# An encoder layer on eight cores: the memory attention moved into the projection stage, tanh in place of SiLU for the z part, output weights and row tables fetched in the joined stage, half steps regrouped

### Which function is being tuned?

```
h    = rms_norm(x, norm_pre_w)
proj = h @ w_in[l]
aq, ak, av, bqkv, ba, bb, mq, z = split(proj)     # widths 1024,256,256,1536,8,8,512,2048
y_a  = axial_gqa_attention(rope(norm(aq)), rope(norm(ak)), av)      # 8 heads, 2 kv heads, 4096 x 4096
y_b  = rms_norm(bidir_gated_deltanet(conv_silu(bqkv), ba, bb))      # 4 heads, 2 directions, chunks of 64
mk, mv = split(rms_norm(mem, mem_norm_w) @ w_mem_kv)                # 4 heads, 256 memory tokens
y_m  = softmax(mq @ mk.T * 128**-0.5) @ mv
mix  = concatenate([y_a, y_b, y_m]) * silu(z)
out  = x + rms_norm(mix @ w_out, norm_post_w)
```

### Which lines change?

- The memory attention moves into stage_proj: the norm, transposes and weights of the memory into and behind the B part, and the 32 blocks between the z tiles, one for every three z tiles from tile 16 (function m_block). Each block now makes its mq tile itself (8 matmuls on hT) from weights held in preb[0]; mqT_s is gone, and so is stage_mem. Reciprocal and product stay on DVE.
- The z tiles are evacuated with tanh on ScalarE and then (tanh + 1) times the projection on DVE, with the weights halved by npreh: silu(z) = (tanh(z/2) + 1) * z/2. They rotate over 3 PSUM banks, not 4.
- w_out is loaded (4 times 2 MB, on POOL's queue) and cast in 16 pieces by POOL in every second step of the joined stage (WS = 2); stage_out begins with the weights in place.
- The half steps of a block go in groups of four: key tiles n to n + 3 with j = 0, then the same with j = 1. normalise follows the last half step of each j, which is now the fifth from the end and the last.
- SP issues load_gr one step earlier (s + 3 at phase 4) and load_eg at phase 0, not 7.

```diff
-        groups = [1536 + 512 * i for i in range(3)] + [3088] + [3600 + 512 * i for i in range(4)]
+        groups = [(w_in_v, 1536 + 512 * i, npre) for i in range(3)] + [(w_mem_v, 512 * i, nmem) for i in range(2)]
+        groups += [(w_in_v, 3088, npre)] + [(w_in_v, 3600 + 512 * i, npreh) for i in range(4)]
+        wdst = lambda g: wm if g == 5 else wbf[g % 2]
-        w_free = {2: (b_mm, 4 * NB), 3: (b_mm, 8 * NB), 4: (b_mm, 12 * NB), 5: (z_mm, 4 * NB), 6: (z_mm, 8 * NB), 7: (z_mm, 12 * NB)}
+        w_free = {2: (b_mm, 4 * NB), 3: (b_mm, 8 * NB), 4: (b_mm, 12 * NB), 5: (b_cv, 11 * NB), 6: (m_kmm, 6), 7: (m_kmm, 4), 8: (z_mm, 4 * NB), 9: (z_mm, 8 * NB)}
+        MB0, NMB = 16, 4 * NB
+        def m_block(s, k):
+            n = s - MB0 - k
+            return n // 3 if n >= 0 and n % 3 == 0 and n // 3 < NMB else -1
```

PE behind the B part:

```diff
+            pe.wait_ge(m_ht, 2)
+            pe.wait_ge(w_bf, 4)
+            for h in range(4):
+                if h >= 2:
+                    pe.wait_ge(m_kv, h - 1)
+                for kc in range(8):
+                    i = pe.matmul(ps[:, 6 + h % 2, 0:256], wbf[1][:, kc, hs(h)], hmT[:, kc, :], start=(kc == 0), stop=(kc == 7))
+                i.then_inc(m_kmm, 1)
+            pe.wait_ge(w_bf, 5)
+            for kt in range(2):
+                pe.wait_ge(m_kv, 3 + kt)
+                for kc in range(8):
+                    i = pe.matmul(ps[:, 6 + kt, :], hmT[:, kc, hs(kt)], wbf[0][:, kc, :], start=(kc == 0), stop=(kc == 7))
+                i.then_inc(m_kmm, 1)
```

PE in the z loop, after the 8 matmuls of z tile s:

```diff
+                b = m_block(s, 0)
+                if b >= 0:
+                    h, tb = b // NB, b % NB
+                    if b >= 1:
+                        pe.wait_ge(m_q, b)
+                    for kc in range(8):
+                        i = pe.matmul(ps[:, 3, :], wm[:, kc, hs(h)], hT[:, kc, tb * 512:(tb + 1) * 512], start=(kc == 0), stop=(kc == 7))
+                    i.then_inc(m_mm, 1)
+                b = m_block(s, 1)
+                if b >= 0:
+                    pe.wait_ge(m_q, b + 1)
...
+                    for kt in range(2):
+                        pe.matmul(ps[:, 4 + kt, :], mkT[:, b // NB, hs(kt)], mq[b % 2][:], start=True, stop=True).then_inc(m_s, 1)
+                b = m_block(s, 2)
+                if b >= 0:
+                    if b >= 1:
+                        pe.wait_ge(m_y, b)
+                    for kt in range(2):
+                        pe.wait_ge(m_p, 2 * b + kt + 1)
+                        pe.matmul(ps[:, 6, :], mvp[:, kt, b // NB, :], pT[2 * (b % 2) + kt][:], start=(kt == 0), stop=(kt == 1))
+                        pe.matmul(ps[:, 7, :], c.onesb[:], pT[2 * (b % 2) + kt][:], start=(kt == 0), stop=(kt == 1)).then_inc(m_o, 1)
```

ACT in the z loop:

```diff
-                act.activation(out=fst[s % 4][:], in_=ps[:, s % 4, :], func=AF.Copy if s < 4 * NB else AF.Silu).then_inc(z_f, 1)
+                    act.activation(out=th[s % 4][:], in_=ps[:, s % 3, :], func=AF.Tanh).then_inc(z_th, 1)
```

DVE in the z loop:

```diff
+                    dve.scalar_tensor_tensor(out=fst[s % 4][:], in0=th[s % 4][:], scalar=1.0, in1=ps[:, s % 3, :],
+                                             op0=ALU.add, op1=ALU.mult).then_inc(z_f, 1)
+                b = m_block(s, 2)
+                if b >= 0:
+                    dve.wait_ge(m_o, 2 * b + 2)
+                    dve.reciprocal(rec[:], ps[:, 7, :]).then_inc(m_rec, 1)
+                    dve.wait_ge(m_rec, b + 1)
+                    if b >= 2:
+                        dve.wait_ge(m_out[b % 2], 16 * (b // 2))
+                    dve.tensor_tensor(yst[b % 2][:], ps[:, 6, :], rec[:], ALU.mult).then_inc(m_y, 1)
```

In stage_main:

```diff
+        G = 4
+        order = [(n + k, j) for n in range(0, NT, G) for j in range(2) for k in range(G)]
+        last = [max(i for i, (n, j) in enumerate(order) if j == half_step) for half_step in range(2)]
...
+            load_gr(2)
             for s in range(NCH + 2):
                 for k in range(14):
+                    if k == 0 and s + 1 < NCH:
+                        load_eg(s + 1)
                     if k == 1 and s + 2 < NCH:
                         load_bq(s + 2)
-                    if k == 4 and s + 2 < NCH:
-                        load_gr(s + 2)
-                    if k == 7 and s + 1 < NCH:
-                        load_eg(s + 1)
+                    if k == 4 and s + 3 < NCH:
+                        load_gr(s + 3)
...
+            def load_wo(k):
+                if k >= 1:
+                    pool.wait_ge(w_cast, 4 * k)
+                pool.dma_start(out=wos[:], in_=w_out_v[:, 4 * k:4 * k + 4, :]).then_inc(w_load, 16)
+
+            def cast_wo(k):
+                if k % 4 == 0:
+                    pool.wait_ge(w_load, 16 * (k // 4 + 1 + 1))
+                if 8 <= k < 12:
+                    pool.tensor_tensor(c.wo[:, k, :], wos[:, k % 4, :], dwt[:, 0].to_broadcast([128, 1024]), ALU.mult).then_inc(w_cast, 1)
+                else:
+                    pool.tensor_copy(c.wo[:, k, :], wos[:, k % 4, :]).then_inc(w_cast, 1)
+            pool.dma_start(out=dwt[:, 0, :], in_=c.dw_d).then_inc(w_load, 16)
+            load_wo(0)
...
+                if s % WS == WS - 1 and s // WS < 16:
+                    cast_wo(s // WS)
+                    if s // WS % 4 == 3 and s // WS < 15:
+                        load_wo(s // WS // 4 + 1)
...
-                dve.wait_ge(a_o, (b + 1) * HB - 1 + j)
+                dve.wait_ge(a_o, b * HB + last[j] + 1)
```

In stage_out:

```diff
-            pe.wait_ge(o_wc, 4)
```

More of the change, by code:

```diff
@@ L499, in pool_program @@
                 if g >= 2 and 0 <= part < 4:
+                    if g == 3 and part == 0:
+                        pool.wait_ge(gt_in, 64)
                     cast_w(g, part, 4)
@@ L525, in sp_program @@
                 sp.wait_ge(f_out[i], 16 * ((NBC + ZS) // 4))
+            for i in range(2):
+                sp.wait_ge(m_out[i], 16 * (NMB // 2))
         def gate_pe():
@@ L631, in pe_program @@
-                if s >= 4:
-                    pe.wait_ge(z_f, s - 3)
-                else:
-                    pe.wait_ge(b_fv, NBC - NQK)
-                for kc in range(8):
-                    i = pe.matmul(ps[:, s % 4, :], wbf[g % 2][:, kc, hs(cl)], hT[:, kc, tb * 512:(tb + 1) * 512],
-                                  start=(kc == 0), stop=(kc == 7))
-                i.then_inc(z_mm, 1)
-        def act_program():
+                if s < ZS:
+                    g, cl, ct, tb = z_tile(s)
+                    if tb == 0 and cl == 0:
+                        pe.wait_ge(w_bf, g + 1)
+                    if s >= 3:
+                        pe.wait_ge(z_f, s - 2)
+                    else:
+                        pe.wait_ge(b_fv, NBC - NQK)
+                    for kc in range(8):
+                        i = pe.matmul(ps[:, s % 3, :], wbf[g % 2][:, kc, hs(cl)], hT[:, kc, tb * 512:(tb + 1) * 512],
+                                      start=(kc == 0), stop=(kc == 7))
+                    i.then_inc(z_mm, 1)
@@ L641, in act_program @@
             for s in range(2, NBC + 4):
                 v, e = s - 2, s - 4
+                if s == NQK + 8:
+                    for t in range(2):
+                        act.wait_ge(m_tr, t + 1)
+                        act.copy(hmT[:, :, hs(t)], c.psb(6 + t).rearrange("p (k t) -> p k t", k=8)).then_inc(m_ht, 1)
                 f, h = v % 4, e % 4
@@ L1345, in dve_program @@
             for hh in range(NH):
-                if hh % HB >= HB - 2:
-                    normalise(hh // HB, hh % 2)
+                if hh % HB in last:
+                    normalise(hh // HB, last.index(hh % HB))
                 for k in range(phases(hh)):
@@ L1662, in build_nc @@
             stage_proj(c, hT, wst, wbf)
+        c.wo = c.tile(top, "wo", [128, 16, 1024], BF16)
         stage_main(c)
-        stage_mem(c)
         stage_out(c)
```

290 lines of the change are left out of this document (114 added, 176 removed).

### What did one profiled run look like?

The page is one execution under the profiler, slowest core; times in us unless marked ns, Lnnn a source line. Parts: engine busy times, 40 slices in busy tenths (PEclk is TensorE's granted clock), DMA queues, the critical chain, the costliest instruction groups (busy, mean ns, idle before and its releaser), DMA issues. The chain is left out here.

```text
span 3237.3 us, 97109 instructions; the slowest of 8 cores (3183.0 to 3237.3 us)
## 1 busy us (share of the span) xinstructions
PE 2732.7 (84%) x36370; PEld 1763.9 (54%) x36478; DVE 1553.0 (48%) x2522; ACT 1747.4 (54%) x4052; POOL 1115.2 (34%) x1012
## 2 busy tenths in 40 slices
PE   3788799999995999898999999999899994417887
PEld 1344444444443777676777777777677772103443
DVE  2565355520002555555556655665556664941222
ACT  2555377733333676666677666777677762201111
POOL 4555534300102333323333334443334332113333
PEclk9777688999997999999999999999999997758899
DMA  6443311223225222322222222222222312255665
GB/s 188 131 115 95 82 37 64 76 82 103 77 77 105 42 39 44 44 41 42 45 43 46 44 46 50 47 50 47 45 48 49 56 29 93 62 184 181 212 208 179
DMA packets 392804, 262.63 MB, mean 81 GB/s; under 512 B 257280, under 2 KB 363408, under 8 KB 392096
## 3 DMA queue, kind: packets, MB, share of 16 engines
q1 hardware_dynamic: 376832, 199.13, 26.3%
q0 software_dynamic: 15520, 57.27, 5.2%
HBM read 176.37 MB, written 79.95 MB: 79 GB/s over the span
## 5 line engine op out<-in xcount | busy, mean ns | idle before, releaser
L1317 ACT ACTIVATE sb_pT<-ps 128x384 bf16<-128x384 f32 (+1 forms) x2816 | 1137.9, 487 | 431.1 <-PE ps L1287 426.0
L1287 PE MATMUL ps<-sb_qt,sb_kT 128*128 128x384 bf16 (+1 forms) x2816 | 917.2, 328 | 99.2 <-ACT sb_pT L1317 72.8
L1304 PE MATMUL ps<-sb_vp,sb_pT 128*128 128x129 bf16 x8192 | 932.4, 222 | 43.3 <-DVE sb_rec L1341 20.7
L1304 PEld LDWEIGHTS ps<-sb_vp,sb_pT 128*128 128x128 bf16 x8192 | 699.8, 99 | 234.0 <-issue 71.6
L1287 PEld LDWEIGHTS ps<-sb_qt,sb_kT 128*128 128x128 bf16 x2816 | 276.4, 98 | 170.7 <-issue 114.2
L1233 POOL TENSOR_TENSOR sb_Sp<-sb_St,sb_EDC 128x512 f32<-128x512 f32 x126 | 140.6, 1116 | 574.7 <-DVE sb_St L1063 574.7
L636 PE MATMUL ps<-sb_hT,sb_wbf 128*128 128x512 bf16 x1254 | 275.4, 379 | 2.3 <-ACT sb_fst L653 0.9
L1036 DVE TENSOR_TENSOR sb_NI<-ps,sb_msk 128x256 f32<-128x256 f32 x256 | 108.6, 424 | 305.2 <-PE ps L925 304.8
L1037 DVE COPY sb_W<-ps 128x768 f32<-128x768 f32 x256 | 242.7, 948 | 0.0
L636 PEld LDWEIGHTS ps<-sb_hT,sb_wbf 128*128 128x128 bf16 x1280 | 125.1, 98 | 152.2 <-issue 1.8
L601 PE MATMUL ps<-sb_hT,sb_wbf 128*128 128x512 bf16 x753 | 199.4, 410 | 6.5 <-PEq L421 5.3
(11 more groups left out here) (203 smaller groups left out, 4221.0 us busy)
## 6 DMA issues: line engine op xcount, KB each, us to landing
sb_xt<-x SPq DMA_DIRECT2D x64, 512.0 KB, 5.1
sb_BQ<-bT_s SPq DMA_DIRECT2D x128, 192.0 KB, 4.4
sb_wst<-w_in POOLq DMA_DIRECT2D x11, 2048.0 KB, 13.2
szT_s<-sb_fst SPq DMA_DIRECT2D x128, 128.0 KB, 1.9
sb_EG<-grow_s SPq DMA_DIRECT2D x128, 128.0 KB, 4.6
sb_sz<-szT_s SPq DMA_DIRECT2D x8, 2048.0 KB, 9.5
out<-sb_yt POOLq DMA_DIRECT2D x32, 512.0 KB, 6.1
bT_s<-sb_fst SPq DMA_DIRECT2D x96, 128.0 KB, 1.9
```

Source lines behind the costliest of these rows:

```text
L1287: pe.matmul(ps[:, hh % 3, 0:w * 128], kT[:, g, n * 128:(n + 1) * 128], qt[b % 2][:, j * w * 128:(j + 1) * w * 128], start=True, stop=True) ...
L1304: i = pe.matmul(acc(j, a), pT[hh % NP][:, hs(a)], vp[:, kt, g, 0:129], start=(kt == 0 and a == 0), stop=(kt == NT - 1 and a == w - 1))
L1317: act.activation(out=pT[hh % NP][:, 0:w], in_=ps[:, hh % 3, 0:w], func=AF.Exp, scale=SCALE).then_inc(a_p, 1)
```

### What were the times without the change?

| | us |
|---|---|
| median of 3 runs (3200.73 to 3213.0) | 3203.33 |
| profiled execution, its time | 3238.81 |
| profiled execution, span of its slowest core (core 2) | 3237.3 |
| spans of the eight cores | 3183.0 to 3237.3 |
| PE, ACT, DVE, POOL busy, of the span of core 2 | 84%, 54%, 48%, 34% |

### What happened to the run time?

Change in run time: -6.8%.

The changed kernel takes 2988.93 us (median of 4 runs, 2978.92 to 3003.55) where the kernel before, beside it on the chip, takes 3208.16 (4 runs, 3200.73 to 3215.31). The ratio is 0.932, with a 95% interval of 0.927 to 0.937: 219 us less, 6.8%. The prediction was 2954 us, 249 less. The time is inside its range; the gain was 30 us too large.

What follows compares the result with a forecast made beforehand. PE was taken to set the z part and joined stage, DVE's reciprocals the memory stage. Terms -180, +41.7, +27.5, +2.5, -80, -32, +6, -35 sum to -249: 3203 to 2954 us, range 2905 to 3030.

Steps and rivals of the forecast that it cites:

- Memory stage and output start: Memory stage gone, -180 us; output stage's first w_out matmul earlier, -38, with +3 for queued y loads, -35.
- z part: Z loop: 192 added matmuls at 0.217 us cost +41.7 us, PE staying the bound and DVE's reciprocal hidden.
- the rival of the table loads: Z part: two 1.28 us loads a round between tanh and exp cost 32 to 82 us, say 3000; chance 0.06.
- the rule on die-wide throttling: Clock rival: joined stage at 0.81 costs +367 us, z part +75, time 3300 or more; chance 0.03.
- Change-over and start of the main part: B to z: +24.5 us for POOL's casts, +2 lower clock, +1 last evacuation; joined stage's start +6.
- The weights' load: Joined stage's start: first 2 MB w_out load shares DMA engines with kT, v and first BQ, +6 us (0 to 13).
- B part: B part: two DVE scalings for the memory could hold PE's next copies, 0 to 2.8 us, taken +2.5.
- Half steps in fours: Joined stage: PE's 35.5 us of waits for normalise go, taken as 32 us less (15 to 36).
- Row tables: Joined stage: GR and EG loaded earlier end ScalarE's decay waits, 80 us less (60 to 100).
- "stall moves" rival: Joined stage: POOL comes late with casts, EG or squares; half the 80 or none gained, say 3015; chance 0.12.
- so nothing new is held: Joined stage: load_eg moved ahead of load_bq(s + 2), whose wait is the same, holds nothing new, nor does store_y.

Runs made afterwards that it cites:

- experiment 3: Changed kernel with w_out loaded and cast in the output stage again, as before; no ratio interval, two quickest runs 3019.59 and 3023.49 us.
- experiment 11: Changed kernel with first z group cast before mq's, nmem on its own semaphore, first output weights requested later; ratio to the kernel before 0.934.
- experiments 8: Kernel before with only GR loaded one step earlier, EG left at phase 7; ratio to the kernel before 0.986.
- experiment 7: Changed kernel with EG back at phase 7, GR still one step earlier; ratio to the kernel before 0.927.
- experiments 1: Kernel before with both row-table moves alone, GR one step earlier and EG at phase 0; ratio to the kernel before 0.994.
- 4 to 7: Changed kernel with SP paced 16 half steps behind scores (0.927); paced closely (0.941); closely, BQ at phase 5, GR at 9 (0.928); unpaced, EG at phase 7 (0.927).
- 9: Changed kernel fetching only 8 of 128 BQ partitions from the third step on, same instructions; ratio to the kernel before 0.916.

### Why was the prediction right, and where it was wrong?

**Memory stage and output start: right.** Forecast -180 and -35, measured -220.4 together (-221.7 and +1.3). The first w_out matmul came 20.2 us after the stage's first load; 18 to 20 were forecast.

**z part: right.** +44.3 for +41.7. 1472 matmuls in 322.7 us are 0.219 us each. The forecast argued that DVE's reciprocal hides behind PE with 2.6 us to spare. The groups of the z loop (core 7), which answer to the earlier trace rows:

```profile
L699 PE MATMUL ps<-sb_hT,sb_wbf 128*128 128x512 bf16 x1024 | 238.9, 381 | 13.9 <-POOL sb_wbf L508 13.4 <-DVE sb_fst L839 0.4
L844 DVE RECIPROCAL sb_rsd<-ps 128x512 f32<-128x512 f32 x32 | 107.2, 3351 | 0.0
...
L781 ACT ACT_TABLE_LOAD x1 | 1.3, 1283 | 10.0 <-PE ps L699 10.0
```

The 32 reciprocals take the same 107 us as in the memory stage, and PE waited 0.4 us in all for DVE's product: the whole stage of 180 us became 44 us of matmuls because its slowest engine now works under another's cover. One table load in the loop: tanh and exp alternate in it 32 times without another. That is what the Trainium skill, "ScalarE: Activation LUTs", section "Table sets: the hidden batching unit", says of the two sharing a set; the trace agrees, and the rival of the table loads falls. The clock was 0.99 in the z loop and 0.98 in the main part, with all eight cores in dense matmuls (0.99 to 1.00 in the z loop on each of them); the rule on die-wide throttling of the Trainium skill, "TensorE: Matmul & The Clock Gate", section "Seeing it yourself", would have shown 0.81 there, and the rows don't; here the measurement decides.

**Change-over and start of the main part: right, 5 us better.** 20.9 + 7.7 = 28.6 for 24.5 + 2 + 1 + 6 = 33.5. The releaser of the first z matmul is POOL's cast, as forecast. From the start of the second memory group's cast (674.61) to the end of the z group's (698.68) it is 24.1 us where the forecast had 28.4, because the z group's load landed 8.5 us after its issue at 682.17, not 13.2, and so before POOL came to its cast at 691.65. The weights' load costs its 6 us (experiment 3).

**B part: too small.** +5.5 for +2.5 (0 to 2.8): the wait of DVE for small tables at the start of the part, and PE's lower clock behind it (experiment 11), not the scalings that I had costed.

**Half steps in fours: the size depends on the order.** normalise's 35.6 us are gone. Alone the part gave 26.9, since 14 came back as waits for exps. With GR early, EG at phase 7 and the output weights' work, the fours took the main part from 1610.5 to 1559.8 (experiments 8 and 7), 50.7 us, above the forecast's 15 to 36.

**Row tables: the step that failed.** The forecast took 80 (60 to 100). The mechanism was right, and better than its own doubt: the held queue doesn't matter with GR a step ahead, ScalarE no longer waits, the "stall moves" rival in the form written (POOL late with casts, EG or squares) did not happen. Wrong was the sentence on EG, "so nothing new is held", from which I took that the move costs nothing. It holds nothing; what it does is send 640 KB a step within 2 us, and, behind a hold, everything at once. I had asked of a moved DMA only who waits for it, and not what else uses the DMA engines in that moment, where the list of them has an instruction queue. Measured: with EG back at phase 7 the main part is 110.9 us under before's (1670.7 - 1559.8), and the forecast for tables and fours together was 112. So EG's move is as large as the miss of the main part, +24.0 us (experiment 7), and +21.6 without the other parts (experiments 1 and 8).

That the rest comes to 110.9 for 112 is in part luck. The two terms don't stand by themselves. GR early alone gave 60.2 us, the low end of its 60 to 100, and the fours on top of it 50.7. The other way round the fours gave 26.9 and the tables on top of them 84.0. So 24 us belong to the pair, and the forecast's 80 and 32 are right in one order only. GR early alone also raised the gaps from 13.4 to 31.0 us, a cost that the forecast had at nothing, and that what it won elsewhere covered. As a wait that takes the place of the one removed, the gaps were the kind of thing that the rivals should have held with a price, and none did.

**Shown and not shown.** Shown: EG's place, SP's pace and the distance between BQ and its neighbours each change gaps and time together (4 to 7), and taking BQ's bytes away alone takes the gaps away (9). Shown by the traces too: the gaps end behind packets of the instruction queue q8 that began late (201 of 213). Not shown: that these packets hold PE's own instructions, which is read from the queue's name and from that timing, and where they had waited, as a trace has a packet only from its start. Why the kernel with EG at phase 7 keeps 27 us of gaps is answered only in part by the holds at block starts. The last 10 us between the forecast and the medians (229 by the stretches, 219 by the runs) lie between executions: the profiled one took 2978.92 us, the median of the runs is 2988.93.

### What carries over to other kernels?

When an edit moves DMAs, sum what is released at the same moment, above all behind a queue that stands in line with a wait at a block's start, and not only what waits for them; spread the loads over the step, or pace the queue by an engine's counter. Read "issue" gaps on PE beside the DMA view of the same microseconds before blaming an engine. And move one table at a time: here GR a step earlier was the whole gain, and EG's move, made in the same breath for the same reason, took a third of it back.

### What did the hardware show beyond the forecast?

A table pair that SP issues into full queues occupies its queue for up to 10.78 us, against 1.07 us with BQ's bytes cut down: the issuer is held, not only the transfer.

Two small operations of DVE stretched beside a cast of POOL. In the change-over (core 7) the addition at line 611, of 128x256 elements, took 7.77 us (0.43 in the kernel before), and ended 0.3 us after POOL's cast of 683.12 to 690.15 did; so it was on the other cores. The product at line 616 took 7.21 beside the next cast. It did so on cores 0, 3 and 7, where the cast had begun 0.1 us before it; on the other five the product came first, 0.6 us or more ahead of the cast, and took 0.42 or 0.43 (core 4 is the last line below). The copies at 608 together took 6.85 beside the cast before.

```profile
675.64 6.85 DVE L608 COPY sb_xn<-sb_gates 64x256 f32<-64x256 f32 x4
682.67 7.77 DVE L611 TENSOR_TENSOR sb_xn<-sb_xn,sb_dtbt 128x256 f32<-128x256 f32 x1 [0.17 <-DVE sb_xn L608]
...
691.75 7.21 DVE L616 TENSOR_TENSOR sb_xn<-sb_xn,sb_nA 128x256 f32<-128x256 f32 x1 [1.23 <-ACT sb_xn L587]
...
692.36 0.43 DVE L616 TENSOR_TENSOR sb_xn<-sb_xn,sb_nA 128x256 f32<-128x256 f32 x1 [1.24 <-ACT sb_xn L587]
```

In the z loop it was not so: beside three more of these casts the reciprocals took 3.35 us and the (tanh + 1) products 0.68 to 0.69, as without them; these read from PSUM, where the stretched ones have all their inputs in on-chip memory outside it. The stretching cost nothing here, as nothing on the path waited for them, but a DVE operation of the stretched kind that sets the pace should not lie beside such a cast until this is measured by itself.
